# Folding the pooling weights on chip and reordering the mixer of a macaron decoder step

**Trace summary.** How to read it: one execution, slowest core, us unless ns; L and a number is a source line. 1 busy time by engine, 2 the same in 40 slices (tenths; PEclk the granted TensorE clock), 3 DMA queues, 4 the chain that set the end, 5 groups by cost and what they waited for, 6 DMA issues and landing times.

```text
span 1767.6 us, 23909 instructions; the slowest of 8 cores (1748.5 to 1767.6 us)
## 1 busy us (share of the span) xinstructions
PE 1526.6 (86%) x9292; PEld 873.0 (49%) x9292; DVE 713.6 (40%) x924; ACT 492.9 (28%) x657; POOL 138.5 (8%) x164
## 2 busy tenths in 40 slices
PE   0899998699999957688989387899999999999994
PEld 0566664344444636455644154344566666444453
DVE  1123334353123627642376256523643124351246
ACT  0011111342101613473125234821352100321114
POOL 1001000000000002200000023000000000000000
PEclk9999999899999979889999798999999999999998
DMA  9899876368889673347375842574658546467512
GB/s 192 140 175 196 179 166 148 59 145 159 130 153 166 165 183 109 82 101 140 57 147 126 172 138 68 122 151 70 141 131 166 106 84 138 87 157 133 86 47 105
DMA packets 91264, 230.65 MB, mean 130 GB/s; under 512 B 7648, under 2 KB 28896, under 8 KB 91104
## 3 DMA queue, kind: packets, MB, share of 16 engines
q0 software_dynamic: 34848, 122.53, 43.8%
q1 hardware_dynamic: 56304, 106.59, 19.1%
HBM read 308.03 MB, written 46.40 MB: 201 GB/s over the span
## 4 chain that ended last, share of the span: by engine, by line
PE 66%; DVE 12%; DMA 12%; issue 5%; ACT 4%; SPq 1%; DVEq 0%; ACTq 0%; POOL 0%; POOLq 0%
PE ps L350 64%; DMA glu_dr<-R 4%; DVE R L319 4%; DMA VB<-x_a 3%; DVE VB L322 2%; DVE VB L319 2%; DMA XS<-sconvT 1%; DMA XS<-spoolT 1%; PE ps L717 1%; DVE uhalo L330 1%; ACT L315 1%; ACT scr L315 1%; DVE hA L319 1%; ACT R L315 1%; DMA XS<-xr1b 1%
## 5 line engine op out<-in xcount | busy, mean ns | idle before, releaser
L350 PE MATMUL ps<-hA,ring 128*128 128x348 bf16 x3072 | 466.5, 312 | 21.1 <-ACT scr L315 8.6
L350 PE MATMUL ps<-hB,ring 128*128 128x512 bf16 x2048 | 454.8, 382 | 34.3 <-DVE hA L319 16.0
L350 PE MATMUL ps<-R,ring 128*128 128x348 bf16 (+3 forms) x2378 | 409.4, 333 | 33.5 <-DVE VB L322 16.5
L350 PEld LDWEIGHTS ps<-hA,ring 128*128 128x128 bf16 x3072 | 297.6, 97 | 183.6 <-issue 24.4
L350 PEld LDWEIGHTS ps<-hB,ring 128*128 128x128 bf16 x2048 | 200.8, 98 | 277.7 <-issue 45.1
L350 PEld LDWEIGHTS ps<-R,ring 128*128 128x128 bf16 x2378 | 233.4, 99 | 205.1 <-issue 43.7
L319 DVE TENSOR_TENSOR R<-ps,scr 128x1024 bf16<-128x1024 f32 (+2 forms) x112 | 128.8, 1156 | 475.0 <-PE ps L350 414.4
L315 ACT ACTIVATE scr<-ps 128x1044 f32<-128x1044 f32 (+1 forms) x136 | 140.4, 1032 | 616.5 <-PE ps L350 616.3
L315 ACT ACTIVATE scr<-VB 128x1044 f32<-128x1044 f32 (+3 forms) x56 | 52.8, 942 | 377.7 <-DVE VB L330 202.1
L717 PE MATMUL ps<-VS,XS 128*128 128x256 bf16 x576 | 77.6, 302 | 66.2 <-DMA XS<-tp_dr 39.1
L717 PEld LDWEIGHTS ps<-VS,XS 128*128 128x128 bf16 x576 | 61.4, 108 | 84.1 <-issue 70.9
(11 more groups left out here) (109 smaller groups left out, 806.5 us busy)
## 6 DMA issues: line engine op xcount, KB each, us to landing
ring<-ffn_w_in POOLq DMA_DIRECT2D x44, 1024.0 KB, 10.3
ring<-w_in POOLq DMA_DIRECT2D x20, 1024.0 KB, 12.0
ring<-ffn_w_out POOLq DMA_DIRECT2D x29, 704.0 KB, 8.7
ring<-w_ada POOLq DMA_DIRECT2D x18, 1024.0 KB, 14.6
XS<-tp_dr SPq DMA_DIRECT2D x64, 288.0 KB, 3.7
tp_dr<-VS SPq DMA_DIRECT2D x32, 288.0 KB, 12.4
XS<-x_b SPq DMA_DIRECT2D x16, 512.0 KB, 9.1
VB<-x_a SPq DMA_DIRECT2D x4, 1044.0 KB, 31.5
```

The source lines that it names most:

```text
L350: ins = e.matmul(o, lt, rhs(k)[:, c0:c0 + n], start=(k == 0), stop=(k == nk - 1))
```

**Starting point.**

| what | value |
|---|---|
| time, median of 3 | 1773.87 us |
| the profiled execution: its time | 1769.17 us |
| the profiled execution: span of its slowest core | 1767.6 us |
| TensorE busy | 1526.6 us (86%) |
| VectorE, ScalarE, GpSimd busy | 713.6, 492.9, 138.5 us |
| chain that ended last | TensorE 66%, VectorE 12%, DMA 12%, ScalarE 4% |
| ScalarE's table loads | 39, 50.0 us |
| load of an output weight block of a feed-forward, issue to landing | 704 KB, 8.7 us |
| granted TensorE clock, share of full, mean of a core | 0.954 to 0.961 |

**Reference program.**

```python
a, bg, u_pool, gate_a, gate_b = split(h @ w_in)          # five blocks of 1024
glu = a * sigmoid(bg)
conv = depthwise_conv(glu, prev, width 31) + conv_b
y_a = silu(layer_norm(conv)) @ w_conv_out
for g, w in enumerate((2, 4, 8, 16)):                    # 256 channels each
    pooled[g] = mean(u_pool[g] over the last w positions) - u_pool[g]
mixed = einsum('btgi,gij->btgj', pooled, pool_w)         # four 256 x 256 blocks
y_b = (mixed * pool_scale) @ w_pool_out
merged = sigmoid(gate_a) * y_a + sigmoid(gate_b) * y_b
x = layer_norm(ALPHA * x + gt2 * (merged @ w_out))
```

**Patch.** Once per core, during the output product of the first feed-forward on group B, `pool_w * pool_scale` is multiplied into `w_pool_out`; the product is written to DRAM (`wp_dr`) as bf16, and both mixers load it from there in place of `w_pool_out`, with no pooling products of their own. The gates are `tanh(x/2) + 1`, with the factor 0.5 moved into the modulation and the folded weights. SyncE reads chunk c of `glu_dr` after it has written chunk c+1, and the last one after the first five conv weights; the reads of `sl_dr` likewise. The sample states come in one load each rather than chunk by chunk. In the pooling loop the chunks have another order, halo copies run on ScalarE, the window of 2 has a short form, the sums of squares go from GpSimd to VectorE, and the conv units come one chunk later. The conv statistics are the first step of a background generator. The last feed-forward goes in parts of 512, 384 and 128 tokens, the last with statistics summed by TensorE. The core of the diff:

```diff
-        gate_f = {2: 0.5 / ALPHA, 5: 1.0 / ALPHA, 8: 0.5 / ALPHA}
+        gate_f = {2: 0.5 / ALPHA, 5: 0.5 / ALPHA, 8: 0.5 / ALPHA}
...
+        def fold_loads():
+            o = XS[:, 0:2, :].rearrange("p s n -> p (s n)")[:, 0:2048]
+            dma("sp", "s_pw", [(o, pool_w[:, :])], [], [o])
+            for i in range(8):
+                f = 0.5 if i < 2 else 1.0
+                tsc(poolw[:, i // 2, i % 2, :], o[:, i * 256:(i + 1) * 256], pv("pscale", i), f, ALU.mult, ALU.mult)
+
+        def fold_weight(half):
+            o = VS[:, 0:SLOT]
+            dma("pool", "s_wp", [(o, w_po[half])], [], [o], max_dma_last_dim=8192)
+
+        def fold_step(half, c):
+            wsrc = VS[:, 0:SLOT].rearrange("p (k n) -> p k n", n=512)
+            dst = VS[:, SLOT:2 * SLOT].rearrange("p (k n) -> p k n", n=512)
+            gi, ic = divmod(c, 2)
+            bk = ps[:, 6 + c % 2, :]
+
+            def fn(e):
+                ins = None
+                for j in range(2):
+                    ins = e.matmul(bk, poolw[:, gi, j, ic * 128:(ic + 1) * 128], wsrc[:, 2 * gi + j, :], start=(j == 0), stop=(j == 1))
+                return ins
+            S.add("pe", fn, reads=[poolw[:, gi, :, :], wsrc[:, 2 * gi:2 * gi + 2, :]], writes=[bk])
+            act(dst[:, c, :], bk, AF.Copy)
+            if c == KC - 1:
+                dma("sp", "s_wo%d" % half, [(wp_dr[half], VS[:, SLOT:2 * SLOT])], [VS[:, SLOT:2 * SLOT]], [dk("wp_dr", half)])
...
+            if not sums:
+                act(hh[:, oc, r0:r0 + n], v, AF.Copy)
+                act(h_t["a"][:, oc, r0:r0 + n], v, AF.Square)
+                return
...
+            def glu_read(c):
+                dst = GP[:, 4 * c:4 * c + 4, GHAL:]
+                dma("sp", "gr%d" % (c % 2), [(dst, glu_dr[c].rearrange("(g c) (q m) -> (c q) g m", g=4, q=NQ))], [dk("glu_dr", c)], [dst])
...
-                dst = GP[:, 4 * c:4 * c + 4, GHAL:]
-                dma("sp", "gr%d" % (c % 2), [(dst, glu_dr[c].rearrange("(g c) (q m) -> (c q) g m", g=4, q=NQ))], [dk("glu_dr", c)], [dst])
+                if c > 0:
+                    glu_read(c - 1)
                 bg.step(1)
...
-                for acc, cur, z0, eng, i in ((s1, cu(u), cu(0), "dve", 0), (s2, sq, sqc[0], "pool", 1)):
+                for acc, cur, z0, eng, i in ((s1, cu(u), cu(0), "dve", 0), (s2, sq, sqc[0], "dve", 1)):
...
             ublk = {1: wblock(w_in[5]), 0: wblock(w_in[4])}
-            gb_w = [wblock(w_in[8]), wblock(w_po[0])]
+            gb_w = [wblock(w_in[8]), wblock(wp_dr[0], key=[dk("wp_dr", 0)])]
             for gi in range(NTOEP):
                 tload(gi)
-            for i, c in enumerate((6, 7, 4, 5, 2, 3, 0, 1)):
+            for i, c in enumerate((6, 0, 4, 2, 7, 1, 5, 3)):
...
-                if first:
-                    mset(U[:, :, 0:UH], 0.0)
-                else:
-                    cpy(U[:, :, 0:UH], uhalo[:, c, :, :])
+                if not first:
+                    act(U[:, :, 0:UH], uhalo[:, c, :, :], AF.Copy)
...
-                conv_unit(2 * i)
-                cpy(uhalo[:, c, :, :], U[:, :, NM:UR])
-                tt(P[:, 1:4, 2:UR], U[:, 1:4, 2:UR], U[:, 0:3, 2:UR], ALU.add)
-                tt(P[:, 0, 2:UR], U[:, 0, 2:UR], U[:, 3, 1:UR - 1], ALU.add)
-                Sb = P
-                if w >= 4:
+                act(uhalo[:, c, :, :], U[:, :, NM:UR], AF.Copy)
+                pl = pooled(c)
+                pl4 = pl[:, 0:NP].rearrange("p (q n) -> p q n", n=NM)
+                if w == 2:
+                    tt(pl4[:, 1:4], U[:, 0:3, UH:UR], U[:, 1:4, UH:UR], ALU.subtract)
+                    tt(pl4[:, 0], U[:, 3, UH - 1:UR - 1], U[:, 0, UH:UR], ALU.subtract)
+                    if first:
+                        mset(pl4[:, 0, 0:1], 0.0)
...
-                conv_unit(2 * i + 1)
...
+                if i > 0:
+                    conv_unit(2 * i - 2)
+                    conv_unit(2 * i - 1)
+            conv_unit(NG // 2 - 2)
+            conv_unit(NG // 2 - 1)
...
-                act(P3(scr[oc % 2][:, 0:g.W], g), pb(0, g), AF.Sigmoid)
-
-            gate_mm(0, gb_w[0])
+                act(P3(scr[oc % 2][:, 0:g.W], g), pb(0, g), AF.Tanh, scale=0.5)
...
-            S.add("pe", conv_stats, reads=[scb[:, :, :, :], bones[:, :]], writes=[ps[:, 6, :]])
             ms, rsd = mean_sb[:, 512:512 + NM], rstd_sb[:, 512:512 + NM]
-            finish_stats(ps[:, 6, 0:NM], ps[:, 6, NM:512], ms, rsd)
-            rstd_of(rsd, 0)
+
+            def conv_norm():
+                S.add("pe", conv_stats, reads=[scb[:, :, :, :], bones[:, :]], writes=[ps[:, 6, :]])
+                finish_stats(ps[:, 6, 0:NM], ps[:, 6, NM:512], ms, rsd)
+                rstd_of(rsd, 0)
...
             def gen_convln():
+                conv_norm()
+                yield
...
-                            d_ = siluln(c)[:, 0:NP]
-                            dma("sp", "sr%d" % (c % 4), [(d_, sl_dr[c])], [dk("sl_dr", c)], [d_])
+                            if c > 0:
+                                sl_read(c - 1)
...
-            for oc in range(KC):
-                gi, jh = divmod(oc, 2)
-                b = oc % 2
-                mm(bank(b, g), lambda k, gi=gi, jh=jh: poolw[:, gi, k, jh * 128:(jh + 1) * 128],
-                   lambda k, gi=gi: pooled(2 * gi + k), 2, poolw[:, gi, :, :], [pooled(2 * gi), pooled(2 * gi + 1)])
-                act(P3(mixs(oc), g), pb(b, g), AF.Copy, scale=pv("pscale", oc))
-                bg.step(1)
-
-            def gated(w_g0, w_y, rhs_fn, y_rs, gate_b, w0=None):
+            def gated(w_g0, wy, rhs_fn, y_rs, gate_b, w0=None):
                 for half in range(2):
-                    s_g, s_y = w0 if w0 and half == 0 else (wblock(w_in[w_g0 + half]), wblock(w_y[half]))
+                    s_g, s_y = w0 if w0 and half == 0 else (wblock(w_in[w_g0 + half]), wy(half))
                     vy = sl(s_y, KC, 512)
                     for cc in range(4):
                         oc = half * 4 + cc
-                        if not (gate_b and oc == 0):
-                            gate_mm(oc, s_g)
-                        bg.step(1)
+                        gate_mm(oc, s_g)
+                        if oc > 0:
+                            bg.step(2)
                         mm(bank(1, g), lambda k, cc=cc, vy=vy: vy[:, k, cc * 128:(cc + 1) * 128], rhs_fn, KC, ring[:, s_y, :], y_rs)
                         z = scr[oc % 2][:, 0:g.W]
-                        m1 = chunk(VB, g, oc)
+                        m1 = R[:, 8352 + oc * 2088:8352 + oc * 2088 + 2 * g.W].bitcast(F32) if oc < 5 else chunk(VB, g, oc)
                         if gate_b:
-                            tt(P3(m1, g), pb(1, g), P3(z, g), ALU.mult)
+                            stt(P3(m1, g), P3(z, g), 1.0, pb(1, g), ALU.add, ALU.mult)
                         else:
-                            tt(P3(z, g), pb(1, g), P3(z, g), ALU.mult)
+                            stt(P3(z, g), P3(z, g), 1.0, pb(1, g), ALU.add, ALU.mult)
                             tt(merged(oc), z, m1, ALU.add)
-                        bg.step(1)
-
-            gated(8, w_po, mixs, [mixs(k) for k in range(KC)], True, gb_w)
+                        bg.step(2 if oc else 3)
+
+            gated(8, lambda h: wblock(wp_dr[h], key=[dk("wp_dr", h)]), pooled, [pooled(k) for k in range(KC)], True, gb_w)
...
-            n1, n2 = 768, 256
+            parts = ((0, 512), (512, 384), (896, 128))
...
+            def stat_mm(c):
+                def fn(e):
+                    e.matmul(p6, ones_bf[:, :], hh[:, c, c0:c0 + n], start=(c == 0), stop=(c == KC - 1))
+                    return e.matmul(p7, ones_bf[:, :], h_t["a"][:, c, c0:c0 + n], start=(c == 0), stop=(c == KC - 1))
+                S.add("pe", fn, reads=[hh[:, c, c0:c0 + n], h_t["a"][:, c, c0:c0 + n], ones_bf[:, :]], writes=[p6, p7])
+
+            for part, (r0, rn) in enumerate(parts):
+                feed = feeds[part]
                 for oc in range(KC):
                     v = wsl[oc].rearrange("p (k n) -> p k n", n=128)
-                    b = 3 * (oc % 2)
-                    outs = [(ps[:, b + i, 0:384], i * 384, 384) for i in range(2)] if part == 0 else [(ps[:, b + 2, 0:n2], n1, n2)]
-                    pp = ps[:, b:b + 2, 0:384] if part == 0 else ps[:, b + 2:b + 3, 0:n2]
-                    mm(outs, lambda k, v=v: v[:, k, :], lambda k: hid(g, k), FC, wsl[oc], rs)
-                    resid(g, pp, None, oc, gm, feed.got[oc], c0, n)
+                    bk = 3 * (oc % 2) + part
+                    mm([(ps[:, bk, 0:rn], r0, rn)], lambda k, v=v: v[:, k, :], lambda k: hid(g, k), FC, wsl[oc], rs)
+                    resid(g, ps[:, bk:bk + 1, 0:rn], None, oc, gm, feed.got[oc], r0, rn, sums=part < 2)
                     feed.load()
-                    bg.step(2)
+                    if part == 2 and oc > 1:
+                        stat_mm(oc - 2)
+                    bg.step(1 if part < 2 else 2)
                 bg.drain()
-                if part == 0:
```

(157 more changed lines are left out.)

3 lines of the change are left out of this document (2 added, 1 removed).

**Effect.** Change in run time: -3.3%.

The changed kernel takes 1712.4 us (median of 4 runs, 1708.5 to 1716.55) against 1770.34 us of the kernel before in the same job (1766.54 to 1776.69): ratio 0.967, 95% interval 0.9628 to 0.9711. Of two later runs (the halo alone and both loop edits together) the times given are medians of the three fast executions out of four, 1716.96 and 1734.77 us; with the one in which a die ran slow they would be 1718.7 and 1735.61 us. The span of the profiled execution's slowest core falls from 1767.6 to 1709.6 us, by 58.0 us. That difference is the sum of large pieces of both signs.

A forecast was written before the change was run, and what follows sets the result against it. The prediction took TensorE, busy 1526.6 of 1767.6 us, as the bound. Its terms, 30 + 24 + 28 + 8 - 30 = 60 us gained, led from 1773.87 to about 1714 us, range 1684 to 1756.

The forecast's parts named there:

- the cost: Output product of group B: multiplying the weights, with added products, moved weight loads and GpSimd queue stops, charged 30 us in all.
- the gains: Conv start 30 us, pooling stretches 24, products and statistics behind them 28, and the end 8, before the charge.
- The conv start: Start of conv in the mixers: TensorE waited 39.1 us for conv weights behind SyncE's reads; about 30 us back.
- The pooling loop and the products behind it: Both mixers: fewer VectorE waits, 12 us per stretch, 24 in all; products vanish, statistics move, 14 us each, 28 in all.
- alternates with TensorE and ScalarE rather than filling: Pooling stretches: VectorE busy only 56 of 84 and 55 of 84 us; fewer waits should take 12 us off each.
- The multiplied weights: Group B's output product: 32 added products (about 7 us), two weight loads of 15.6 us each, queue stops; 30 us charged.
- a GpSimd queue that stops twice for a buffer: Ahead of output weights once loaded early; within the 30 us charge, or about 25 us each in the slower case (0.06).
- The DMA share of 0.99 before: Stretch that receives the multiplication: DMA at 0.99 with TensorE busy 60 of 60 us, cited against the gains.
- a possible stop of VectorE of 10 us: State load stops VectorE 10 us more; part of the slower case, about 1790 us, chance 0.06.
- The end: Last 256 columns took 36 us with TensorE busy 24; three parts should give back about 8 us.

**Why the prediction was right, and where its terms were not.**

The time, 1712.4 us, is within 2 us of the 1714 us forecast, and the direction is right. The sum of the parts is right only because two large errors have opposite signs: the cost was forecast at 30 us and was 69, the gains at 90 and were about 128, of them 21 in a stage that the forecast gave nothing. That the two errors cancel is luck.

**Main cause.** The kernel became faster because the mixers lost their idle time: from the first conv unit to the first product with the pooling output weights they went from 109.7 to 65.1 us and from 103.6 to 65.8 us, 82.4 us together (75 like for like, since one projection of 3.6 us now lies ahead), while the stage that now multiplies the weights grew by 68.6 us. The pieces ahead of the conv units lost 19.4 us, of which reading the chunks later gives 14 (undone alone: 1726.07 us). The first output product of group A lost 20.6 us, by the state loads (put alone into the kernel before: 1745.07 us against 1766.96), the new end 5.2 us; all the rest grew by 1.0. The sum is the 58 us by which the span fell.

**The conv start.** Forecast: 30 us back, because the conv weights stood in SyncE's queue behind the reads of the gated linear unit. The mechanism held: SyncE's wait for the writes fell from 45.4 to 7.2 us in mixer A and came back to 43.6 us when each read was put behind its write again. The size was about 27 us like for like (7.1 and 19.5 us), and 14 us of it hang on the reads themselves; the rest was not isolated. The first conv unit still waited 6.6 and 4.6 us.

**The pooling loop and the products behind it.** Forecast: 24 us from the loop and 28 us from the products and statistics. The traces put about 41 us on the vanished stretch behind the loops (20.6 and 20.2 us from the statistics to the first product), 34.6 us on the loops up to the statistics (89.1 to 68.7 us and 83.4 to 69.3 us), and 7 us on that product now standing ahead of the statistics. The step that was too small is "alternates with TensorE and ScalarE rather than filling": it saw the symptom and not that the waits were a circle. VectorE set the left halo of chunk i+1 behind the sums of chunk i, ScalarE could not evict the projection before that (41.5 us of waiting in mixer A), the evictions of the conv unit stood behind it in ScalarE's order, and VectorE's next addition waited for those (21.0 us; a further 16.5 us, ahead of the first, belong to the conv start). With the halo back on VectorE alone the kernel took 1716.96 us and the two loops 4.2 us more than after the change, with the conv units back in the middle alone 1718.95 us and 9.3 us, with both 1734.77 us and 26.7 us: two cures of the same circle, each nearly enough. They carry 27 of the 34.6 us; the rest was not isolated, among it the squares moved from GpSimd, the short window 2 and the chunk order. That the products' stretch went is read from the trace, no run put the products back. The forecast put nothing on the tanh gates: ScalarE's table loads fell from 39 to 20 (50.0 to 25.7 us), yet from the first product with the pooling output weights to the end of mixer A it is 157.4 us against 158.9, so little of that shows in the time.

The Trainium skill, page "PSUM — Partial Sum Buffer", section "Engine vs sequencer instructions", says that the queues of ScalarE, VectorE and GpSimd are strictly first in, first out. The trace agrees: in one chunk the conv products were finished at 674.2 us and ScalarE evicted them from 678.1, behind a projection for whose halo it had waited 8.5 us.

**The multiplied weights.** Forecast: 30 us, of them about 7 for products, the rest for transfers and for a GpSimd queue that stops twice for a buffer. The stops were named and mis-sized: GpSimd's queue stood 30.3 and 39.3 us, so that the output weights went out only when TensorE wanted them, and TensorE stood 23.75 and 19.75 us for them, 43.5 us in all. Behind each gap it ran slower, 44 products in 11.0 us in place of 9.66: the granted clock was 0.50 while it stood (543 to 560 us), the lower of its two levels (1.2 and 2.4 GHz), 0.59 and 0.58 on average over the first 3.4 us of work behind the two gaps, and 1.00 from there. The fold's own products waited 11.1 us for a PSUM bank that they share with the modulation blocks. Sending the same weights through the ring, so that the queue need not stop, took the kernel to 1667.12 us, 45 us less, with the same bytes moved, and TensorE's waits for output weights from 43.5 to 8.4 us; so the place in the queue, not the transfers, was the larger part. The DMA share of 0.99 before, which the forecast took as a warning, was no limit: TensorE was busy 60 of 60 us there, on blocks that the queue had sent ahead (the first was issued at 454.50 us and used from 484.05).

By the stages this part, as made, does not pay for itself: 68.6 us spent for about 41 us of stretch that the mixers lose, part of which belongs to the statistics moved under the gate products. Through the ring the stage is 27 us above before, and by these figures it pays; no run left the multiplication out.

**The sample states.** The forecast has no gain for them, only a possible stop of VectorE of 10 us. They gave 21.9 us alone. Before, VectorE stood in line for 16 small loads of which it could hold two at a time, 45.5 us of waits in one stage, and group B's first product waited 16.0 us for the modulation behind them (the line names `hA`, an addition that VectorE ended at the same moment). One load has one wait of 13.7 us, and TensorE works through it: its 528 products of that stage take 78.77 us without a gap. How much of the gain is the whole load, and how much that the sums of the pooling states now come a stage later, no run separates. This was the omission of the forecast; the line of TensorE's 16.0 us was in the trace of before.

**The end.** Forecast 8 us, measured 5.2. The last part is 128 tokens, but VectorE's residual and norm still set its pace there.

**What to carry to other kernels.**

A transfer that waits for a buffer holds every later transfer of its queue: give it a slot that comes free in the order of the queue, or issue it later, and look at the queue's own timeline, where 43.5 us of TensorE's idle time were two stops. When two engines each wait for the other once per iteration, look for one write to move (a halo, an initial value) or a consumer to shift by one iteration; either may do, and undoing one alone will not show its worth. A forecast whose sum is right can hold terms that are wrong by half; the table of stages shows it.

**What the runs showed of the hardware that was not expected.**

A wait of 30.1 us by one engine cost about 5 us of time (the halo alone back on VectorE, 1716.96 against 1712.4 us), since the engine that it waited for waited back no longer than without it: 15.0 us against 14.5.

The small halo copy of 128 x 24 elements took 1.25 us on VectorE in the kernel before (median of 16 copies), 0.22 us on ScalarE in the changed one, and 0.18 us on VectorE in the run that put it back there. The difference between the two on VectorE is GpSimd: before, it summed the squares at the same time. The kernel before shows both: the 14 copies that met an addition of GpSimd took 1.24 to 1.26 us, the two that met none 0.18 us. One of each, by its timeline:

```profile
636.79 0.18 DVE L330 COPY uhalo<-R 128x24 f32<-128x24 f32 x1 [5.43 <-ACT ups L315]
...
703.89 1.42 POOL L319 TENSOR_TENSOR rstd_sb<-rstd_sb,scr 128x512 f32<-128x512 f32 x1 [8.54 <-ACT scr L315]
...
704.09 1.25 DVE L330 COPY uhalo<-R 128x24 f32<-128x24 f32 x1
```

GpSimd ends at 705.31 us and the copy at 705.34: the copy, begun later, lasted until GpSimd's addition ended. The Trainium skill, page "GPSIMD Engine Reference", section "1. Specifications", says that GpSimd shares its SBUF interfaces with VectorE and that they contend when VectorE works in a 2-port mode or with two SBUF inputs; the rows agree in that a copy waits. So the move of the squares to VectorE took about 1.07 us off each such copy (1.25 less 0.18), about 15 us of VectorE's time over 14 copies, beside what the additions themselves cost there; no run isolated its share of the loop's gain.
